# A fused two-block network: conditioning blocks summed on TensorE in four column groups

### Which function is being tuned?

```python
mod = jax.nn.silu(c) @ cond_w + cond_b
shift1, scale1, gate1, shift2, scale2, gate2 = jnp.split(mod, 6, axis=-1)
h = adaln(x, shift1, scale1)          # layer_norm(x) * (1 + scale) + shift
...
x = layer_norm(ALPHA * x + gate1[:, None, :] * y1, ln1_g, ln1_b)
h2 = adaln(x, shift2, scale2)
...
x = layer_norm(ALPHA * x + gate2[:, None, :] * y2, ln2_g, ln2_b)
```

### Which lines change?

Each block's eight tiles are multiplied on TensorE. `silu(c)` stands in column 0 of a 32-column stationary tile whose other columns are zero; four of these products go to four different groups of 32 output partitions of a bank, and the other four accumulate onto them. DVE then adds the bias row (chosen by a column of the identity) to the bank and writes the result to one SBUF tile, and a product of all ones with that tile sums over the partitions. So a block becomes three steps, on TensorE, DVE and TensorE, which the job list places apart. GpSimd clears the two tiles at the start, and the bias load waits for that. DVE's weighted sums and TensorE's bias products are gone, and a slot of the ring is free after the first step.

```diff
-WEIGHED = {2: 5, 0: 5, 3: 5, 1: 5, 6: KD, 7: KD, 8: KD, 9: KD, 10: KD, 11: KD}
-MOD_BEFORE_MV, MOD_AFTER_WU = ((), (8,)), ((6, 7), (9,))
+MOD_ORDER = (2, 0, 3, 1, 4, 5, 6, 7, 8, 9, 10, 11)
+MOD_BESIDE = ((6, 7), (8, 9))
...
-        silu_c = mem_kv[:, :].rearrange("p (k t) -> p k t", t=P)
+        silu_c = mem_kv[:, 0:KD * 32].rearrange("p (k t) -> p k t", t=32)
+        mod_sum = mem_kv[:, KD * 32:KD * 32 + 512]
...
+            def mod_parts(i):
+                b, w = begin("modp", i), weights(512, "cond", i)
+                loaded(pe, "cond", i)
+                for first in (0, 4):
+                    for q in range(4):
+                        last = mm(b[32 * q:32 * q + 32, :], silu_c[:, first + q, :], w[:, first + q, :], start=(first == 0), stop=(first == 4))
+                done(last)
             def modulation(i):
                 b = begin("mod", i)
-                w = weights(512, "cond", i)
-                mm(b, ident[0:12, i:i + 1].to_broadcast([12, P]), cond_b, start=True, stop=False)
-                n = WEIGHED.get(i, 0)
-                if n < KD:
-                    loaded(pe, "cond", i)
-                for k in range(n, KD):
-                    last = mm(b, silu_c[:, k, :], w[:, k, :], start=False, stop=(n == 0 and k == KD - 1))
-                if n:
-                    pe.wait_ge(sem("mod_weighed"), list(WEIGHED).index(i) + 1)
-                    last = mm(b, ones[:, :], w[:, 0, :], start=False, stop=True)
-                done(last)
+                was_emptied(pe, "modp", i)
+                done(mm(b, ones[:, :], mod_sum, start=True, stop=True))
...
-            for i in (2, 0, 3):
+            for i in (2, 0):
+                mod_parts(i)
                 modulation(i)
+            mod_parts(3)
             input_T(0)
+            modulation(3)
+            mod_parts(1)
             modulation(1)
...
+            mod_parts(4)
+            copies_T("kkd")
             modulation(4)
-            copies_T("kkd")
-            modulation(5)
             channel_mean("conv_mean", conv, "conv_ready")
+            mod_parts(5)
             copies_T("kend")
             copies_T("bend")
             copies_T("v")
+            modulation(5)
             channel_mean("conv_var", conv_t, "conv_sq_ready")
...
-                for i in MOD_BEFORE_MV[t]:
-                    modulation(i)
+                mod_parts(MOD_BESIDE[t][0])
...
+                    if blk in (2, 8):
+                        modulation(MOD_BESIDE[t][blk // 8])
...
+                    if blk == 4:
+                        mod_parts(MOD_BESIDE[t][1])
...
-                for i in MOD_AFTER_WU[t]:
-                    modulation(i)
...
+            def mod_bias(i):
+                n = MOD_ORDER.index(i)
+                if n:
+                    computed(dve, "mod", MOD_ORDER[n - 1])
+                computed(dve, "modp", i)
+                empty(v.scalar_tensor_tensor(out=mod_sum, in0=cond_b, scalar=ident[:, i:i + 1], in1=bank("modp", i), op0=ALU.mult,
+                                             op1=ALU.add), "modp", i)
...
-                weigh(4)
+                mod_bias(MOD_BESIDE[t][0])
...
-                    if blk < 32:
-                        weigh(4 if blk < 16 else 3)
+                    if blk == 4:
+                        mod_bias(MOD_BESIDE[t][1])
...
-            weigh(5)
```

### Where does the old version spend its time?

The page is one execution under the profiler, slowest core; times in us unless marked ns, Lnnn a source line. Parts: engine busy times, 40 slices in busy tenths (PEclk is TensorE's granted clock), DMA queues, the critical chain, the costliest instruction groups (busy, mean ns, idle before and its releaser), DMA issues.

```text
span 1435.4 us, 15901 instructions
## 1 busy us (share of the span) xinstructions
PE 1217.2 (85%) x5458; PEld 810.7 (56%) x5458; DVE 986.4 (69%) x1781; ACT 516.8 (36%) x1109; POOL 588.3 (41%) x625
## 2 busy tenths in 40 slices
PE   6997699998888878777889877887769987899997
PEld 2984578837546333233344333333349965699986
DVE  6599888568663576666787666666574565587763
ACT  1565221113333323322444232233225534356551
POOL 4056123003654677777775777777600020000000
PEclk9999898999999999999999988888879998899999
DMA  9363104244999999999999999999955323355430
GB/s 354 125 246 117 59 3 174 90 146 164 404 389 375 337 409 409 410 409 410 409 410 384 382 410 410 409 409 410 409 199 201 123 80 126 100 189 181 177 140 29
DMA packets 139767, 381.00 MB, mean 265 GB/s; under 512 B 10707, under 2 KB 37742, under 8 KB 139706
## 3 DMA queue, kind: packets, MB, share of 16 engines
q0 software_dynamic: 73728, 268.47, 47.5%
q1 hardware_dynamic: 64656, 108.87, 21.9%
q10 hardware_dynamic: 1322, 2.85, 0.6%
HBM read 379.10 MB, written 1.05 MB: 265 GB/s over the span
## 4 chain that ended last, share of the span: by engine, by line
PE 53%; DVE 15%; DMA 11%; POOL 11%; issue 5%; ACT 3%; DVEq 1%; ACTq 1%; SPq 0%; POOLq 0%
PE banks L1076 16%; DMA arena<-in_peer_u,arena 9%; PE banks L776 7%; PE banks L778 7%; PE banks L777 7%; POOL arena L668 6%; POOL arena L675 4%; PE banks L1035 3%; DVE weight_ring L1879 2%; PE banks L720 2%; DVE arena L1955 2%; DMA weight_ring<-in_cond_w 2%; PE banks L1016 1%; DVE arena L2057 1%; PE banks L749 1%
## 5 line engine op out<-in xcount | busy, mean ns | idle before, releaser
L1076 PE MATMUL banks<-arena 128*128 128x512 f32 x1012 | 504.7, 663 | 120.2 <-ACT arena L1577 113.6
L2208 DVE SCALAR_TENSOR_TENSOR arena<-arena,banks 128x1024 f32<-128x1024 f32 x256 | 311.5, 1221 | 198.4 <-DMA arena<-in_peer_u,arena 170.0
L1076 PEld LDWEIGHTS banks<-arena 128*128 128x128 f32 x1012 | 213.3, 214 | 408.8 <-issue 289.7
L675 POOL DMA_INDIRECT arena<-in_peer_v,arena x256 | 242.2, 946 | 120.2 <-PE banks L1076 69.6
L668 POOL DMA_INDIRECT arena<-in_peer_u,arena x256 | 246.2, 962 | 78.0 <-issue 74.6
L778 PE MATMUL banks<-hi_h,low_slot 128*128 128x256 f32 (+2 forms) x600 | 171.7, 286 | 0.0
L1571 ACT ACTIVATE arena<-arena 128x8 f32<-128x8 f32 x32 | 6.7, 209 | 346.1 <-DVE arena L2208 346.1
L778 PEld LDWEIGHTS banks<-hi_h,low_slot 128*128 128x128 f32 (+2 forms) x600 | 113.0, 188 | 0.6
L776 PE MATMUL banks<-hi_h,hi_w 128*128 128x256 f32 (+1 forms) x352 | 101.4, 288 | 2.7 <-DVE lo_h L2313 2.7
L777 PE MATMUL banks<-lo_h,hi_w 128*128 128x256 f32 (+1 forms) x352 | 100.0, 284 | 0.0
L1566 ACT ACTIVATE arena<-ident,arena 128x128 f32<-128x128 f32 x256 | 78.3, 389 | 4.8 <-issue 4.2
(11 more groups left out here) (370 smaller groups left out, 2115.1 us busy)
## 6 DMA issues: line engine op xcount, KB each, us to landing
weight_ring<-in_cond_w SPq DMA_DIRECT2D x12, 2048.0 KB, 9.4
weight_ring<-in_w_in SPq DMA_DIRECT2D x11, 2048.0 KB, 8.2
weight_ring<-in_ffn_w_up SPq DMA_DIRECT2D x20, 1024.0 KB, 6.8
weight_ring<-in_ffn_w_down SPq DMA_DIRECT2D x5, 2048.0 KB, 7.9
weight_ring<-in_w_out SPq DMA_DIRECT2D x4, 2048.0 KB, 7.6
weight_ring<-in_peer_wq SPq DMA_DIRECT2D x4, 2048.0 KB, 14.2
arena<-in_peer_u,arena POOLq DMA_INDIRECT x256, 8.8
arena<-in_peer_v,arena POOLq DMA_INDIRECT x256, 8.6
```

Source lines behind the costliest of these rows:

```text
L675: g.indirect_dma_start(v_rows[:, j, :], None, A["peer_v"], bass.IndirectOffsetOnAxis(ap=row, axis=0)).then_inc(sem(f"v_in_{j}"), 16)
L1076: last = mm(acc[i], diag[:, r, j, :], v_rows[:, j, i * 512:(i + 1) * 512], start=False, stop=False)
L2208: ins = v.scalar_tensor_tensor(out=u_rows[:, j, :], in0=u_rows[:, j, :], scalar=1.0, in1=h2_banks[t], op0=ALU.mult, op1=ALU.mult, accum_ou ...
```

### What were the times without the change?

| | |
|---|---|
| median of 3 runs | 1430.85 us (1430.8 to 1433.88) |
| profiled execution | 1437.14 us, span 1435.4 us |
| TensorE busy | 1217.2 us (85%) |
| DVE busy | 986.4 us (69%) |
| chain that ended last | PE 53%, DVE 15%, DMA 11%, POOL 11% |
| L1879, DVE's weighted sums | 58 instructions, 59.6 us, mean 1028 ns (median 752 ns) |
| mean granted TensorE clock | 0.914 |

### What happened to the run time?

Faster: a run takes 0.51% less time than it did.

The kernel takes 1424.59 us (median of 7 runs, 1423.18 to 1428.46) against 1433.51 us before (7 runs, 1430.21 to 1435.07): a ratio of 0.9949, 95% interval 0.9932 to 0.9967. The profiled execution has a span of 1422.8 us.

The account below looks back on a forecast made before the run. The prediction took transfers of four conditioning blocks to bound the opening, and DVE's weighted sums, about 31 us, to alternate with TensorE around the inverses. Gains less losses came to 7 us, giving 1423 us, range 1412 to 1432.

Parts of the forecast that it names:

- four quarters at once: A block's eight products on TensorE: quarter-width groups overlap as half-width ones did, taking some 2.1 us.
- the way to slower: Quarter-width groups do not overlap: a block takes 8.4 us, DVE waits, kernel near 1455 us; slower had chance 0.08.
- The levels: Inside the block-wise inverses: without DVE's sums TensorE sets the pace, near 6 us each, against 6 to 7.5.
- the sums' excess: In each inverse: time of DVE's weighted sums beyond TensorE's pace, forecast to go; no separate size stated.
- the tail behind the inverse: After each inverse: it loses 4.2 us in the first half, 2.1 in the second.
- the new steps: In each inverse: new parts and all-ones products take 4 us between levels.
- The last two blocks: At the last two conditioning blocks: gains of 0.7 and 1.1 us.
- The opening: Start of the kernel, bound by four conditioning block transfers: ends near 34.3 instead of 35.7, gaining 1.5 us.
- The convolution: In the convolution: DVE and ScalarE get steps on the path, losing 2 us.
- The rival explanation, the freed tails: Inverses: sums were covered; gain is bias and all-ones products no longer behind them. Posed with the experiments, no chance given.

### Why was the prediction right, with terms that were not?

The forecast was 1423 us, 1412 to 1432, a gain of 7 us in the sum (which from the 1430.85 us known then gives 1423.9). Measured were 1424.59 us and, up to the output product of the first network block, a gain of 7.9 us. The total is right partly by luck, because errors cancelled: the recurrence with its two inverses gained more than forecast (13.3 instead of 7.5 us), and what stands ahead of it lost 5.5 us where a loss of 0.5 was forecast.

**The main cause of the measured gain** is that DVE's weighted sums no longer set the pace of the recurrence, the stretch from the first masking of the pairs to the output product, in which the two inverses lie. With six of the eight sums of each of blocks 6 to 11 left out of the old kernel, and TensorE's products left where they were, this stretch fell from 129.4 to 119.9 us and the kernel from 1433.2 to 1421.95 us. The whole change brought it to 116.0, and three more profiles of the changed kernel with small edits elsewhere have 115.4 to 116.6. No transfer stands on the chain there, before or after, so the ring slots that come free earlier gained nothing in it. Before, DVE had 0.3 us of idle time ahead of 36 of the levels' additions; after the change it waits 36.7 us for TensorE there.

**The condition: four quarters at once.** The forecast said that four quarter-width groups would overlap as half-width ones did, and a block's eight products take 2.1 us. They take 1.85 to 1.92 at the full clock. With all eight put into one quarter they took 6.98, and the kernel 1469.1 us: the way to slower that the prediction named (no overlap, 1455 us, 8.4 us a block) is what the kernel would pay in one quarter, and it did not come to pass. The Trainium skill ("TensorE: Matmul & The Clock Gate", Measured speedup vs the span model) gives 2.38 times for three column tiles (M=32, N=512); the 3.8 times for four that this case shows agrees in kind.

**The levels.** The forecast put a level at near 6 us of TensorE's work. For each half it counted a gain from the sums' excess over that, a gain from the tail behind the inverse and a loss of 4 us by the new steps: 2.7 and 3 us in all, which leaves 2.5 and 4.9 us for the excess (2.7 + 4 - 4.2, and 3 + 4 - 2.1). Measured from the pairs to the first product behind the tail, the first half took 43.8 instead of 48.7 us, the second 41.7 instead of 46.0: gains of 4.9 and 4.3. The mechanism was right; the term that was mis-sized is the excess in the first half. With the sums alone left out of the old kernel the halves gained 5.2 and 5.0 us, and a level then takes 5.5 us. The new steps cost about the 4 us that were forecast: 3.9 in the first half (1.85 + 0.86 + 1.16) and 3.6 in the second (0.86 + 1.85 + 0.86). The granted clock, which the forecast left out, acted both ways: the second half's first two sets of products took 2.94 and 2.49 us before, at 0.69, and 2.05 and 1.78 after, at 1.00; the first half's first set took 3.78 us after, at 0.57.

**The last two blocks.** Forecast 0.7 and 1.1 us; measured 4.2 together, from 25.6 to 21.4 us. Bias and all-ones products of blocks 10 and 11 had held 5.5 us on the chain (1.05 + 2.01 and 1.36 + 1.06); block 10's all-ones product and block 11's eight products now hold 2.7 (0.86 + 1.85). The rest goes with the per-head variance, which took 3.33 us before, at a granted clock of 0.58, and 1.98 after, at 1.00. With the sums alone left out of the old kernel this part gained 0.3 us, so the sums are not its source: the place of these products is, with some 2.8 us by the chain, and the clock.

**The opening: a gain of 1.5 us forecast, a loss of 1.8 measured.** The last shift starts at 34.83 us, 0.9 earlier than before, where 1.5 was forecast. But the granted clock from 39 to 48 us was 0.79 instead of 1.00, and the first input product took 9.13 us instead of 7.17. A run that only moved block 5's products in the convolution, so with the very same opening, got 1.00 there, and 7.17 us. At a clock of 1.00 from 25 to 48 us the first input product ended at 45.87 us with the old opening (in the kernel with narrow bias and all-ones products) and at 44.93 with the new one: a gain of 0.9 us. So the loss goes with the clock of the execution profiled. What sets that clock is open, and that the change makes the lower one likelier is not ruled out: the three profiles with the old opening all had 7.17 us, of the three with the new one two had 9.1 and 9.2. Five products added for TensorE in the opening's waits went with a clock of 1.00 as well, which settles nothing, as the same clock came without them.

**The convolution: a loss of 2 us forecast, 3.6 measured.** The forecast put them on new steps of DVE and ScalarE. DVE's new step for block 4 (0.74 us) did delay the mean, by 0.6 us. The other 3.0 lie between the mean and the pairs (15.2 instead of 12.2 us), and are TensorE's: block 5's products and its all-ones product stood on the chain there with 2.56 and 0.86 us. With the products moved into TensorE's wait ahead of the mean the stretch took 13.5 us: their place cost 1.7 of the 3.0.

**The rival explanation, the freed tails.** The other way to read the gain is that bias and all-ones products no longer stand behind the inverses. With these products of blocks 6 to 11 cut to 32 columns in the old kernel, the stretch fell by 1.2 us only, to 128.2, although the chain of before shows nearly 12 us of them, and the kernel took 1430.5 us (1423.3 to 1432.5). The two halves gained 2.9 and 1.3 us; behind the second inverse the granted clock was 0.67 (0.89 before) and that part 3.1 us longer. This is one profile, and what lowered the clock in it is not shown. In the changed kernel the tails give up 6.3 us (4.2 and 2.1) and the new steps between the levels take 7.5 (3.9 and 3.6). So moving those products is not where the two halves gained; behind the second inverse it gave the 2.8 us named above.

### What carries over to other kernels?

A sum that a less busy engine makes for another is on the path wherever the two alternate; the idle time ahead of the consumer's instructions (0.3 us against 36.7 here) shows which of the two sets the pace. Here products with few stationary columns paid only when spread over different quarters of the array: 1.85 us against 6.98 for the same eight. And what a removed product is worth is not its duration on the chain: nearly 12 us of products cut gave 1.2 here, with a lower granted clock behind them in the one profile taken.

### What did the runs show of the hardware that was not expected?

- The overlap came whatever order the program names the quarters in. With two products in a row for the same quarter, eight took 1.87 to 1.95 us at the full clock, much as with alternating quarters (1.85 to 1.92). If each product waited for the one ahead of it in the program, the order used would need some five product times of 0.86 us, 4.3 us by this estimate. The Trainium skill ("TensorE: Matmul & The Clock Gate", The mechanism) says that matmuls start and end strictly in program order; this run does not fit that, unless the products were put in another order ahead of the engine, which the trace can't show, as it does not name the quarters.
- The granted clock of the same instructions differs between executions. From 25 to 48 us two executions with the changed opening (one of them with the quarters in the other order) showed 0.77 to 0.79, another 1.00; the two levels are 1.2 and 2.4 GHz, and the first input product took 9.1, 9.2 or 7.2 us accordingly.
- Five products of 128x512 ahead of the convolution's mean, 5.67 us of work that ended 4.5 us before it, left the mean at 3.78 us, as without them (3.75).
- From the output product on, the same instructions took 1133.4 to 1139.2 us over eight profiles, a spread of 5.8 us against a measured gain of 8.9.
